# Inverse root from ScalarE in six norms, and two adaLN slots per chunk in a two-layer streaming encoder

## The edit

ScalarE computes `Abs_reciprocal_sqrt` of the variance straight into the place where the Newton step reads the inverse root; the VectorE reciprocal is gone. Each of the seven chunks of the second part of the first projection now has two adaLN slots ahead of it instead of one, and the turns follow. The two buffers in the ring are given back by the adaLN slots two slots sooner, and the two loads of output weights go out behind slots 15 and 17 instead of 17 and 19.

```diff
--- before.py
+++ after.py
@@ -69,7 +69,7 @@
 EARLY = 4
 LEAD = (0, 1, 2, 4, 5)
 BETWEEN = (3, 6, 7, 8, 9, 10, 11)
-FREE_FROM, LAST_FREE = 9, 16
+FREE_FROM, LAST_FREE = 9, 14
 CORNER = max(WINDOWS)
 
 EA_PAD, EB_PAD, EC_PAD = WA - 1, PB, WC - 1
@@ -204,7 +204,7 @@
         return (0, 1, 4, 5)[i % 4], s - 4
     if i < LAST_FREE:
         return (0, 6, 4, 5)[i % 4], s - 4 if i > FREE_FROM else None
-    return (0, 4)[i % 2], s - (4, 3, 2, 2)[i - LAST_FREE]
+    return (4, 0)[i % 2], s - (4, 3, 2, 2, 2, 2)[i - LAST_FREE]
 
 
 CHUNK_AT = {c: 1 + n for n, c in enumerate(LEAD + BETWEEN)}
@@ -434,10 +434,12 @@
                         if s == EARLY + FREE_FROM:
                             sp.wait_ge(split[0], 2)
                         load_ada(s)
-                    for lane, s in ((0, 17), (1, 19)):
-                        sp.wait_ge(rows_done, s + 1)
-                        load_raw(lane, whole_w[2 * ADA_SLOTS + lane], None)
-                    for s in range(EARLY + LAST_FREE, 2 * ADA_SLOTS):
+                    sp.wait_ge(rows_done, 15 + 1)
+                    load_raw(1, whole_w[2 * ADA_SLOTS + 1], None)
+                    load_ada(EARLY + LAST_FREE)
+                    sp.wait_ge(rows_done, 17 + 1)
+                    load_raw(0, whole_w[2 * ADA_SLOTS], None)
+                    for s in range(EARLY + LAST_FREE + 1, 2 * ADA_SLOTS):
                         load_ada(s)
                     for lane in range(2):
                         load_raw(lane, split_w[3 + lane], 3 - lane)
@@ -748,16 +750,15 @@
                             split_ready(1)
                         project_chunk(0, c // 4 % 2, c, (lambda k: pe.wait_ge(hm_split, k + 1)) if c == 0 else None)
                     for n, c in enumerate(BETWEEN):
-                        ada_rows(EARLY + n)
+                        ada_rows(EARLY + 2 * n)
+                        ada_rows(EARLY + 2 * n + 1)
                         if c == 8:
                             split_ready(0)
                         project_chunk(0, c // 4 % 2, c)
-                        if n == 3:
-                            ada_turn(1)
-                    for s in range(EARLY + len(BETWEEN), 20):
+                        if n % 2:
+                            ada_turn(n // 2 + 1)
+                    for s in range(EARLY + 2 * len(BETWEEN), 20):
                         ada_rows(s)
-                        if s % 4 == 0:
-                            ada_turn(s // 4 - 1)
                     pe.wait_ge(pool_in, 16)
                     pe.wait_ge(pooled, 1)
                     for g in range(KA):
@@ -845,7 +846,7 @@
 
                 w.take("dve")
                 act.wait_ge(dve_read, w.dve.at())
-                act.activation(stat[:, 1, :], stat[:, 0, :], ACT.Sqrt).then_inc(std_ready, 1)
+                act.activation(stat[:, 2, :], stat[:, 0, :], ACT.Abs_reciprocal_sqrt).then_inc(std_ready, 1)
 
             def modulate(l, which):
                 sh = mod_at["sh1" if which == 0 else "sh2"] * KD
@@ -944,16 +945,13 @@
                     for c in LEAD:
                         take_chunk(c)
                     for n, c in enumerate(BETWEEN):
-                        if n == 3:
-                            take_rows(1)
+                        if n % 2:
+                            take_rows(n // 2 + 1)
                         take_chunk(c)
-                        if n == 3:
-                            take_turn(1)
+                        if n % 2:
+                            take_turn(n // 2 + 1)
                         if c == 3:
                             high(0, U_SCALE)
-                    for b in (2, 3):
-                        take_rows(b)
-                        take_turn(b)
                     take_rows(4)
                     for g in range(KA):
                         take_pool(g)
@@ -1163,7 +1161,6 @@
                 u = next_use()
                 dve.tensor_scalar(stat[:, 0, :], ps(u), 1.0 / width, EPS, ALU.mult, ALU.add).then_inc(dve_read, 1)
                 dve.wait_ge(std_ready, n)
-                link(dve.reciprocal(stat[:, 2, :], stat[:, 1, :]))
                 link(dve.tensor_tensor(stat[:, 1, :], stat[:, 0, :], stat[:, 2, :], ALU.mult))
                 link(dve.tensor_tensor(stat[:, 1, :], stat[:, 1, :], stat[:, 2, :], ALU.mult))
                 link(dve.tensor_scalar(stat[:, 1, :], stat[:, 1, :], -0.5, 1.5, ALU.mult, ALU.add))
```

## The program it belongs to

```python
def rmsnorm(x, g):
    y = xf * lax.rsqrt(jnp.mean(xf * xf, axis=-1, keepdims=True) + EPS)
...
    c_act = jax.nn.silu(c)
    for l in range(DEPTH):
        mod = c_act @ w_ada[l] + b_ada[l]          # 1024 -> 6 * 1024, for two rows
        sh1, sc1, g1, sh2, sc2, g2 = ...
        h = rmsnorm(x, norm_mix_g[l]) * (1 + sc1) + sh1
        if l % 2 == 0:   # projection, GLU, conv of 31 taps, layernorm, swish | causal pooling, 4 windows | projection
            y, sa, sb = mix_even(...)
        else:            # projection, gate, conv of 3 taps, gate, projection
            y, scc = mix_odd(...)
        x = x + g1 * y
        h = rmsnorm(x, norm_ffn_g[l]) * (1 + sc2) + sh2
        x = x + g2 * peer(h, ...)                  # top 16 of 128^2 experts, 8 heads
    return rmsnorm(x, final_g), ...
```

## Baseline

| | |
|---|---|
| median of 3 runs | 3791.57 us (3788.01 to 3792.69) |
| the profiled execution: time, span | 3791.0 us, 3789.2 us |
| TensorE matmul busy | 3634.2 us (96%) |
| VectorE busy | 2606.2 us (69%) |
| ScalarE busy | 1027.7 us (27%) |
| mean granted TensorE clock | 0.98 |
| chain that ended last: PE, DMA, DVE, ACT | 91%, 4%, 3%, 1% |
| DMA ring<-whole_w and DMA H<-whole_w in that chain | 2% and 1% |

### Profiler output for the unedited kernel

One profiled execution on the slowest core, in us unless ns is written; L12 is line 12 of the kernel. 1 busy time (PEld: TensorE's weight loads), 2 busy tenths in 40 slices (PEclk: granted clock), 3 DMA queues, 4 the chain that ended last, 5 costly groups with the idle time before them and its releaser, 6 DMA issues.

```text
span 3789.2 us, 72849 instructions
## 1 busy us (share of the span) xinstructions
PE 3634.2 (96%) x31816; PEld 2960.8 (78%) x31816; DVE 2606.2 (69%) x3944; ACT 1027.7 (27%) x922; POOL 11.9 (0%) x34
## 2 busy tenths in 40 slices
PE   7778999999999999999979899999999999999997
PEld 4356888888888888888835688888888888888886
DVE  5857755556665888888744585565666488888886
ACT  3033333333342111111132333233343411111111
POOL 0000000000000000000000000000000000000000
PEclk9889999999999999999989999999999999999999
DMA  7821344554658444545312213454654765455440
GB/s 321 340 90 70 113 159 170 193 180 166 207 191 321 184 191 189 202 183 194 136 67 88 104 68 121 176 192 155 207 191 172 244 278 197 183 194 194 193 184 34
DMA packets 196225, 667.12 MB, mean 176 GB/s; under 512 B 11952, under 2 KB 151360, under 8 KB 152512
## 3 DMA queue, kind: packets, MB, share of 16 engines
q1 hardware_dynamic: 190608, 663.67, 47.0%
q10 hardware_dynamic: 5392, 0.56, 0.1%
q0 software_dynamic: 32, 0.01, 0.0%
HBM read 514.72 MB, written 149.49 MB: 175 GB/s over the span
## 4 chain that ended last, share of the span: by engine, by line
PE 91%; DMA 4%; DVE 3%; ACT 1%; issue 0%; SPq 0%; DVEq 0%; ACTq 0%
PE PS L730 38%; PE PS L686 35%; PE PS L661 5%; PE PS L598 4%; PE PS L716 3%; PE PS L578 2%; DMA ring<-whole_w 2%; PE PS L611 1%; PE PS L625 1%; DMA arena<-gates_dram 1%; PE PS L674 1%; DMA H<-whole_w 1%; ACT H L855 1%; DVE ring L1196 1%; PE PS L593 1%; DMA arena<-act_dram 1%
## 5 line engine op out<-in xcount | busy, mean ns | idle before, releaser
L686 PE MATMUL PS<-X,ring 128*128 128x272 f16 x12288 | 1437.0, 279 | 0.0
L730 PE MATMUL PS<-arena,ring 128*128 128x272 f16 x12288 | 1423.7, 279 | 2.7 <-DVE ring L1196 2.7
L730 PEld LDWEIGHTS PS<-arena,ring 128*128 128x128 f16 x12288 | 1202.2, 98 | 224.2 <-issue 3.2
L686 PEld LDWEIGHTS PS<-X,ring 128*128 128x128 f16 x12288 | 1198.8, 98 | 218.7 <-issue 0.4
L1196 DVE SCALAR_TENSOR_TENSOR ring<-ring 128x4096 f16<-128x4096 f32 x149 | 659.0, 4423 | 638.1 <-ACT ring L864 629.5
L864 ACT ACTIVATE ring<-ring 128x4096 f16<-128x4096 f32 x149 | 538.5, 3615 | 1155.3 <-PE PS L730 1119.4
L1542 DVE TENSOR_TENSOR ACC<-PS,ACC 128x544 f32<-128x544 f32 x512 | 362.8, 719 | 236.8 <-PE PS L730 236.8
L1037 ACT ACTIVATE H<-PS 128x544 f32<-128x544 f32 x256 | 160.0, 625 | 974.3 <-PE PS L686 974.3
L1532 DVE TENSOR_TENSOR arena<-arena 128x544 f32<-128x544 f32 x256 | 292.0, 1141 | 45.7 <-DMA arena<-act_dram 45.7
L661 PE MATMUL PS<-X,ring 128*128 128x272 f16 x1536 | 186.4, 282 | 36.6 <-DVE X L1203 36.6
L661 PEld LDWEIGHTS PS<-X,ring 128*128 128x128 f16 x1536 | 149.3, 99 | 70.6 <-issue 42.3
(11 more groups left out here) (150 smaller groups left out, 1565.1 us busy)
## 6 DMA issues: line engine op xcount, KB each, us to landing
ring<-U SPq DMA_DIRECT2D x64, 2048.0 KB, 10.8
ring<-V SPq DMA_DIRECT2D x64, 2048.0 KB, 7.7
act_dram<-H SPq DMA_DIRECT2D x64, 1088.0 KB, 5.0
gates_dram<-ACC SPq DMA_DIRECT2D x68, 1024.0 KB, 5.6
arena<-gates_dram SPq DMA_DIRECT2D x32, 2176.0 KB, 9.4
arena<-act_dram SPq DMA_DIRECT2D x64, 1088.0 KB, 4.9
ring<-split_w SPq DMA_DIRECT2D x17, 2048.0 KB, 9.1
ring<-whole_w SPq DMA_DIRECT2D x12, 2048.0 KB, 10.1
```

What stands on the lines that cost most here:

```text
L686: mm = pe.matmul(ps_halves(u)[:, half, :], parts[lane][:, pu, k * 512 + j * P:k * 512 + (j + 1) * P], H16[:, ph, k, half * HALF:(half + 1) ...
L730: mm = pe.matmul(ps_halves(u)[:, half, :], parts[lane][:, pv, j * D + c * P:j * D + (c + 1) * P], WT[:, grp, pw, j, half * HALF:(half + 1) ...
```

## Expected

At the norms, one chain through TensorE, VectorE and ScalarE was taken to bound the kernel. 3791.6 us less 18.0 us for five norms plus 1.5 us for the adaLN order gave 3775 us, range 3768 to 3783.

## Timing with the edit

The edit hardly moved the run time (-0.49%).

The changed kernel takes 3771.43 us (median of 5 runs, 3770.50 to 3774.18), the kernel before 3791.57 us. The ratio is 0.9951, with a 95% interval of 0.9939 to 0.9962: 20.1 us less, where 16.5 us were forecast.

What follows compares the result with a forecast made beforehand.

Steps and rivals of the forecast that it cites:

- the norms: Dropping the VectorE reciprocal saves about 3.6 us per norm; five norms in series with everything give 18.0 us.
- ScalarE's function and table load: In each norm, the ScalarE function before the dropped reciprocal keeps its shape, and its time and table load stay unchanged.
- The first norm: Its dropped reciprocal gains nothing, because TensorE stands there for a load that lands at 35.5 us.
- The adaLN order: Two adaLN slots ahead of each of the seven chunks instead of one: no work added, net about 1.5 us lost.
- The first term: Last chunk's end moves from 130.0 to about 145.5 us, so VectorE's pooling windows, started at 142.9 us, wait some 3.5 us.
- The second term: Behind the fourth pool matmul, slots 20 and 21 already being there gives back about 2 us.
- The mechanism named in the forecast: Fourth pool matmul waits for VectorE's convolution until 174.1 us, the last four slots follow; weights in memory sooner do not help.
- way to the slower side: Two slots per chunk outrun loads, each chunk waits some 5 us, windows start 30 us later: near 3800 us; slower 0.02.

## Review

### Why the prediction was right, and where it missed

**The main cause.** The time fell by 20.1 us, and the norms are the cause: with the norms alone changed the kernel took 3771.81 us against 3790.89 us of the kernel before on the same chip, 19.1 us of it. In each norm from the second to the sixth, TensorE (or, in the last, the output) waited for a chain of work that held VectorE's reciprocal of 3.55 us, and each of the five came out 3.6 us shorter in the trace (3.59, 3.57, 3.58, 3.59, 3.59), 17.9 us together. The forecast was 18.0 us.

**ScalarE pays nothing for it.** The forecast took ScalarE's function and table load as unchanged. They were: 656 ns and 1283 ns, before and after, in each norm.

**Why the reciprocal was the piece to drop.** For the same 544 columns it took 3.55 us, where a tensor_scalar of the Newton step took 0.44 us and a tensor_tensor 0.72 us. The Trainium skill, "VectorE: DVE Perf Modes", section "First, the fixed hardware budget", explains a reciprocal as an iterative divide with a repeat count of 8. No run here shows that count: the reciprocal took 8.1 times as long as the tensor_scalar, but 4.9 times as long as the tensor_tensor.

**The first norm is hidden.** The forecast gave it nothing, since TensorE stands there for an adaLN load that lands at 35.5 us. It held. With the root and the reciprocal put back in the first norm alone the kernel took 3771.47 us against 3771.43 us. So five sixths of the removed work counted. VectorE's busy time fell by 20.1 us as well, but that is no measure of the gain.

**The adaLN order: a small loss was forecast, the traces show a small gain.** The forecast was 1.5 us lost: 3.5 us of waiting for the last chunk, less 2 us given back behind the fourth pool matmul. The first term was too large. VectorE's windows waited only 1.43 us and began 1.9 us later than before (144.80 against 142.92 us): the forecast added full lengths, while in the trace slots and chunk overlap by some tenths of a microsecond at each border, and the last chunk ended at 144.05 us instead of 145.5. (From 145.5 to 142.9 it is 2.6 us; the other 0.9 us of the 3.5 had no working. ScalarE's step between the chunk and the windows took 0.69 us.) The second term was too small. From the start of the fourth pool matmul to the end of the last slot it took 23.87 us before and 20.47 us after, 3.4 us less. Up to the start of the last slot it is 2.3 us less, near the forecast; the other 1.1 us are the last slot's own matmuls, 3.04 us at a granted clock of 0.61 before and 1.92 us at 1.00 after. The forecast had no term for the clock, and this part can go either way: with the same order and only the first norm's reciprocal put back, the last slot took 3.45 us.

What the order gives in all is small. With the order alone changed the kernel took 3789.15 us against 3790.89 us, and the whole change took 3771.43 us against 3771.81 us with the norms alone: 1.7 and 0.4 us, less than the runs of one kernel differ, so the times alone show neither a gain nor a loss. The traces are finer. From the fifth adaLN slot to the first matmuls on the output weights, the two kernels of the old order took 130.6 and 131.5 us, the three of the new order 128.4 to 129.8 us, so 0.8 to 3.1 us less.

**Why the order gives so little.** The mechanism named in the forecast held: weights that lie in memory sooner do not help. The loads fill the DMA engines from 69% to 95% between 76 and 131 us, yet the last slot starts only 0.4 us sooner. In TensorE's order the last four slots stand behind the fourth pool matmul. This matmul needs a buffer of PSUM, the memory that TensorE writes to, and VectorE frees it between its taps at 175 us. With this read put 8 taps sooner the kernel took 3761.92 us, 9.5 us less than the change; with the early read but the old order it took 3769.63 us. So the order is worth 7.7 us once the read no longer holds it. The forecast's way to the slower side, two slots per chunk outrunning the loads, did not come about: TensorE was busy for all 55 us between 76 and 131 us, and first waited for a load (7.00 us) behind the last chunk. The Trainium skill, "PSUM — Partial Sum Buffer", section "Engine vs sequencer instructions", says that matmuls start and complete in program order; the trace agrees: slot 20 (counted from 0), whose load was issued at 145.96 us, ran at 178.25 us right behind that matmul, with no wait of its own.

**The rest.** The forecast sum was 3775 us, 3.6 us too high. Between the two traces the adaLN stretch went by -1.8 us where +1.5 us were forecast, which would account for 3.3 us of it, though single traces differ by about 1 us there. What is left is TensorE's own speed on short stretches, which the forecast had no term for. The 48 first matmuls on the output weights took 8.56 us at a granted clock of 0.66 before and 7.78 us at 0.73 after, 7.83 us at 0.72 with the norms alone and 8.53 us at 0.66 with the order alone; what raised the clock there is not shown. The 288 matmuls behind the layernorm took 35.92 us before and 35.91 us with the order alone, where TensorE had been idle for 10.5 us, and 35.61 us after and 35.64 us with the norms alone, where it had been idle for 6.9 us.

### What to carry to other kernels

Price a shortened instruction by the number of places in which another engine waits for it: six reciprocals were dropped, five were worth their full 3.6 us and one, behind a load, was worth nothing. When loads are moved sooner, follow the consumer's order to the end of the stretch: if an in-order engine stands at an unrelated instruction in front of them, the gain stays locked until that instruction's own release is moved, here 8 taps sooner for 9.5 us.

### What the runs showed of the hardware

The same TensorE work took two lengths, and the granted clock goes with them. Eight small matmuls behind the first adaLN slots took 1.06 us at a granted clock of 1.00 (2.4 GHz) and 1.88 us at 0.50 (1.2 GHz); the 16 matmuls of a slot took 1.92 us at 1.00 and 3.64 us at 0.50. From the landing of the fourth adaLN slot to the first projection it took 8.55 to 8.81 us with the short length and 9.62 to 9.63 us with the long one. Before that slot TensorE had been idle for 8.45 to 8.79 us in the three traces with the short length and for 7.38 to 7.99 us in the four with the long one, so the longer pause did not bring the lower clock; what decides the level there is not shown. A comparison of single traces at one place is thus uncertain by about 1 us, where the five norms agreed within 0.02 us.

Filling the DMA engines from 69% to 95% of a stretch in which TensorE and VectorE were both busy did not slow TensorE: a slot took 1.92 us and a chunk 5.95 us in both, at a granted clock of 1.00.
